# Output projection and z tiles of head groups 1 and 3 with moving operands over two weight chunks

## The edit

The z tiles of head groups 1 and 3 (`JOINED`) become tiles over both weight chunks of the group: per 128 tokens one tile of 512 columns in place of two of 256. At c = 2 PE projects the tiles of tokens 0 and 1, at c = 3 those of tokens 2 and 3. The moving operand is a view with two pieces of 256 columns, one out of each chunk; the high part of the group's second chunk gets a buffer of its own (`EXTRA`), which lies one fixed step behind that of the first. Silu takes 512 columns at once. In the output projection each half becomes 24 matmuls of 512 columns over two chunks; M2 and M3 swap their columns. In the second half for the first 128 tokens the low-part products come behind the others.

```diff
+JOINED = (1, 3)
 fillers(g, c):
-                [("Z", n, cc, 0) for cc in range(CH)], [("Z", n, cc, 1) for cc in range(CH)])[c]
+                [("Z", n, cc, 2) for cc in (0, 1)] if n in JOINED else [("Z", n, cc, 0) for cc in range(CH)],
+                [("Z", n, cc, 2) for cc in (2, 3)] if n in JOINED else [("Z", n, cc, 1) for cc in range(CH)])[c]
 last_tile(chunk):
-        return ("Z", chunk[1], CH - 1, chunk[2])
+        return ("Z", chunk[1], CH - 1, 2 if chunk[1] in JOINED else chunk[2])
+ENDS.update({("Z", g, 1, 2): MIXN[("Z", g, 0)] for g in JOINED})
 RAWS, HIS = 3, 2
-RAW_SLOT, HI_SLOT = [i % RAWS for i in range(len(MIX))], [i % HIS for i in range(len(MIX))]
-RAW_PREV, HI_PREV = [i - RAWS for i in range(len(MIX))], [i - HIS for i in range(len(MIX))]
+EXTRA = HIS + 2
+RAW_SLOT, RAW_PREV = [i % RAWS for i in range(len(MIX))], [i - RAWS for i in range(len(MIX))]
+HI_SLOT, HI_PREV, TURNS = [], [], []
+for i, k in enumerate(MIX):
+    if k[0] == "Z" and k[1] in JOINED and k[2] == 1:
+        HI_SLOT.append(EXTRA)
+        HI_PREV.append(-1)
+    else:
+        HI_SLOT.append(len(TURNS) % HIS)
+        HI_PREV.append(TURNS[-HIS] if len(TURNS) >= HIS else -1)
+        TURNS.append(i)
...
 mix_high(n) on ACT:
+                if MIX[n] == ("Z", 3, 1):
+                    act.wait_ge(y_spilled, 16 * (GR - 2))
 tiles(keys) on ACT:
-                        free_proj(a.activation(zs[key[1] % 2][:, key[2], 256 * key[3]:256 * key[3] + 256],
-                                               pb(key)[:, 0:256], ACT.Silu), key)
+                        cols, wide = (0, 512) if key[3] == 2 else (256 * key[3], 256)
+                        free_proj(a.activation(zs[key[1] % 2][:, key[2], cols:cols + wide],
+                                               pb(key)[:, 0:wide], ACT.Silu), key)
 project(key) on PE:
+                if kind == "Z" and key[3] == 2:
+                    pe.wait_ge(w_low, MIXN[("Z", a, 1)] + 1)
+                    wh, wl = z_cols[a]
+                    ts = slice(key[2] * P, key[2] * P + P)
+                    tile3(key, [(hT_h[:, k, ts], hT_l[:, k, ts], wh[:, :, k, :], wl[:, :, k, :]) for k in range(KD)])
+                    return
 mix_out(c, halves) on PE:
-                    for i in range(2):
...
-                        wh, wl = columns(("M", 2 * h + i), 0, 256)
-                        tile3(("MO", c, h), [(mT_h[:, k, ts], mT_l[:, k, ts], wh[:, k, :], wl[:, k, :]) for k in range(KD)],
-                              slice(256 * i, 256 * i + 256), i == 0, i == 1)
+                    key, first = ("MO", c, h), c == 0 and h == 1
...
+                    pe.wait_ge(w_high if first else w_low, MIXN[("M", 2 * h + 1)] + 1)
+                    wh, wl = mix_cols[h]
...
+                        pe.wait_ge(m_low, k + 1)
+                        t.matmul(ps, mT_h[:, k, ts], wh[:, :, k, :], start=k == 0, stop=False)
+                        if not first:
+                            t.matmul(ps, mT_h[:, k, ts], wl[:, :, 0, k, :], start=False, stop=False)
+                        o = t.matmul(ps, mT_l[:, k, ts], wh[:, :, k, :], start=False, stop=not first and k == KD - 1)
+                    if first:
+                        pe.wait_ge(w_low, MIXN[("M", 2 * h + 1)] + 1)
+                        for k in range(KD):
+                            o = t.matmul(ps, mT_h[:, k, ts], wl[:, :, 0, k, :], start=False, stop=k == KD - 1)
```

More of the change, by code:

```diff
@@ L298, in program @@
         w_lo += [here(f"w_lo{RAWS + i}", [P, 2 * DM], F32R) for i in range(2)]
+        mix_cols, z_cols, split_to = [], {}, {}
+        for n in JOINED:
+            pair = [MIXN[("Z", n, h)] for h in range(2)]
+            low, far = RAW_SLOT[pair[0]], RAW_SLOT[pair[1]] - RAW_SLOT[pair[0]]
+            assert far > 0 and HI_SLOT[pair[1]] == EXTRA
+            top[0] = pj_off + HI_SLOT[pair[0]] * 8 * KB
+            wide_h = here(f"z_h{n}", [P, 2, (arena + 56 * KB - top[0]) // 4], F32R)
+            top[0] = w_off + low * 8 * KB
+            wide_l = here(f"z_l{n}", [P, 2, far, 2 * DM], F32R)
+            wide = [wide_h[:, :, 0:2 * DM], wide_l[:, :, 0, :]]
+            for h in range(2):
+                split_to[pair[h]] = tuple(w[:, h, :] for w in wide)
+            z_cols[n] = [w.rearrange("p s (k f) -> p s k f", k=KD) for w in wide]
+        for m in (0, 1):
+            pair = sorted((MIXN[("M", 2 * m)], MIXN[("M", 2 * m + 1)]), key=lambda n: HI_SLOT[n])
+            his, raws = [HI_SLOT[n] for n in pair], [RAW_SLOT[n] for n in pair]
+            far = raws[1] - raws[0]
+            assert his[1] - his[0] == 1 and far > 0
+            top[0] = (pj_off, hT_off + 2 * 8 * KB)[his[0] // HIS] + his[0] % HIS * 8 * KB
+            wide_h = here(f"mix_h{m}", [P, 2, KD, 256], F32R)
+            top[0] = (w_off, hT_off)[raws[0] // RAWS] + raws[0] % RAWS * 8 * KB
+            wide_l = here(f"mix_l{m}", [P, 2, far, KD, 256], F32R)
+            mix_cols.append((wide_h, wide_l))
+            for s, n in enumerate(pair):
+                split_to[n] = (wide_h[:, s].rearrange("p k f -> p (k f)"), wide_l[:, s, 0].rearrange("p k f -> p (k f)"))
         top[0] = w_off + MIXN[("SO", 3, 1)] % RAWS * 8 * KB
@@ L532, in tb, with high_part, low_part @@
             return bank[2 + TRAN[key] % 6] if key[0] == "h" else tbank[TRAN[key] % 2]
+        def high_part(n):
+            return split_to[n][0] if n in split_to else w_hi[HI_SLOT[n]]
+        def low_part(n):
+            return split_to[n][1] if n in split_to else w_lo[RAW_SLOT[n]]
         def alone(eng):
@@ L587, in load @@
                 elif kind == "M":
-                    sp.dma_start(raw[:, :].rearrange("p (k f) -> p k f", k=KD), wmo_v[:, :, 256 * a:256 * a + 256]
+                    col = 256 * (0, 1, 3, 2)[a]
+                    sp.dma_start(raw[:, :].rearrange("p (k f) -> p k f", k=KD), wmo_v[:, :, col:col + 256]
                                  ).then_inc(w_loaded[slot], 16)
@@ L1545, in _ @@
                 z = zs[gg % 2][:, c, :]
-                for h in range(2):
+                for h in ((2,) if gg in JOINED else range(2)):
                     wait_proj_read(dve, ("Z", gg, c, h))
@@ L1901, in tile, with tile3 @@
                 o.then_inc(proj_done, 1)
-            def tile3(key, parts, cols=slice(0, 512), first=True, last=True):
+            def tile3(key, parts, cols=slice(0, 512)):
                 i = PROJ[key]
-                if i >= 2 and first:
+                if i >= 2:
                     pe.wait_ge(pfree[i % 2], i // 2)
+                ps = pb(key)[:, cols]
+                if key[0] == "Z" and key[3] == 2:
+                    ps = ps.rearrange("p (s f) -> p s f", s=2)
                 for n, (sh, sl, mh, ml) in enumerate(parts):
[L1909 to L1915, removed]
+                    o = t.matmul(ps, sh, mh, start=n == 0, stop=False)
+                    o = t.matmul(ps, sh, ml, start=False, stop=False)
+                    o = t.matmul(ps, sl, mh, start=False, stop=n == len(parts) - 1)
+                o.then_inc(proj_done, 1)
             def split(chunk):
@@ L2067, in mix_out @@
                 for h in halves:
-                    for i in range(2):
-                        if c and h == 0 and i == 1:
+                    key, first = ("MO", c, h), c == 0 and h == 1
+                    i = PROJ[key]
+                    pe.wait_ge(pfree[i % 2], i // 2)
+                    pe.wait_ge(w_high if first else w_low, MIXN[("M", 2 * h + 1)] + 1)
+                    wh, wl = mix_cols[h]
+                    ps = pb(key)[:, :].rearrange("p (s f) -> p s f", s=2)
+                    for k in range(KD):
+                        if k == KD // 2 and c and h == 0:
                             turned_x1(c - 1, 0)
                             turned_x1(c - 1, 1)
-                        if c == CH - 1 and h == 1 and i == 1:
+                        if k == KD // 2 and c == CH - 1 and h == 1:
                             rank(2)
                             turned_x1(c, 0)
-                        wh, wl = columns(("M", 2 * h + i), 0, 256)
-                        tile3(("MO", c, h), [(mT_h[:, k, ts], mT_l[:, k, ts], wh[:, k, :], wl[:, k, :]) for k in range(KD)],
-                              slice(256 * i, 256 * i + 256), i == 0, i == 1)
+                        pe.wait_ge(m_low, k + 1)
[5 more added lines that the diff above has]
+                        pe.wait_ge(w_low, MIXN[("M", 2 * h + 1)] + 1)
+                        for k in range(KD):
+                            o = t.matmul(ps, mT_h[:, k, ts], wl[:, :, 0, k, :], start=False, stop=k == KD - 1)
+                    o.then_inc(proj_done, 1)
             def logits(c):
```

12 lines of the change are left out of this document (6 added, 6 removed).

## The computation

```
proj = h @ w_in
z, xbc, dt_raw, u, gates = split(proj)
y_ssd = ssd_branch(z, xbc, dt_raw, ...)       # scan over 4 head groups x 4 chunks of 128 tokens
y = y * silu(z); per-group rms norm; y_ssd = y @ w_ssd_out
x = x + (g_ssd * y_ssd + g_pool * y_pool) @ w_mix_out
h = rms_norm(x);  x = x + moe_ffn(h)          # router, top 4 of 32 experts
```

## The kernel as it stood

| what | value |
|---|---|
| median of 3 runs | 1830.36 us (1829.19 to 1831.15) |
| the profiled execution's own time | 1818.44 us |
| its span, first to last instruction | 1816.7 us |
| PE busy | 1785.4 us (98%) |
| DVE, ACT, POOL busy | 78%, 65%, 35% |
| mean granted clock of TensorE | 0.999 |

### One profiled run, no edit

One profiled execution on the slowest core, in us unless ns is written; L12 is line 12 of the kernel. 1 busy time (PEld: TensorE's weight loads), 2 busy tenths in 40 slices (PEclk: granted clock), 3 DMA queues, 4 the chain that ended last, 5 costly groups with the idle time before them and its releaser, 6 DMA issues.

```text
span 1816.7 us, 25532 instructions
## 1 busy us (share of the span) xinstructions
PE 1785.4 (98%) x8997; PEld 1481.5 (82%) x8997; DVE 1410.4 (78%) x1028; ACT 1180.1 (65%) x937; POOL 640.5 (35%) x327
## 2 busy tenths in 40 slices
PE   7999999999999999999999999999999999999998
PEld 6888888778889978888888888888888888888886
DVE  4576776663334689899999999989989999999984
ACT  5655565342223577777777777777777777777775
POOL 5223333630000414533543543543453353354110
PEclk9999999999999999999999999999999999999999
DMA  6434443442337299999999999999999999999951
GB/s 189 131 101 105 117 128 99 117 139 77 103 111 293 74 366 386 370 380 382 376 373 382 379 368 387 384 369 378 389 373 380 385 373 370 389 377 367 388 208 47
DMA packets 151817, 504.51 MB, mean 278 GB/s; under 512 B 13706, under 2 KB 74258, under 8 KB 118132
## 3 DMA queue, kind: packets, MB, share of 16 engines
q1 hardware_dynamic: 141652, 478.49, 70.7%
q0 software_dynamic: 10064, 25.23, 6.0%
q10 hardware_dynamic: 48, 0.07, 0.0%
HBM read 489.60 MB, written 22.25 MB: 282 GB/s over the span
## 4 chain that ended last, share of the span: by engine, by line
PE 88%; issue 3%; POOL 3%; ACT 3%; DVE 2%; DMA 1%; SPq 0%; POOLq 0%; DVEq 0%; ACTq 0%
PE gu_ps L2151 25%; PE dn_ps L2166 12%; PE gu_ps L2155 12%; PE gu_ps L1911 7%; PE gu_ps L1913 7%; PE gu_ps L1912 7%; PE dn_ps L2172 6%; PE et_ps L2137 2%; PE dn_ps L2317 1%; PE gu_ps L2317 1%; PE gu_ps L1933 1%; ACT w_hi L928 1%; PE gu_ps L1900 1%; PE et_ps L2032 1%; POOL slot_rows L848 1%
## 5 line engine op out<-in xcount | busy, mean ns | idle before, releaser
L1725 DVE TENSOR_TENSOR split_l<-ring,split_h 128x2048 fp32r<-128x2048 f32 x384 | 867.9, 2287 | 88.4 <-ACT split_h L1196 84.7
L1196 ACT ACTIVATE split_h<-ring 128x2048 fp32r<-128x2048 f32 x384 | 730.3, 1915 | 146.0 <-PE gu_ps L2155 112.9
L2151 PE MATMUL gu_ps<-split_h,xgT_h 128*128 128x512 f32 x992 | 272.8, 397 | 1.3 <-DVE xgT_l L1731 1.3
L2151 PE MATMUL gu_ps<-split_h,xgT_l 128*128 128x512 f32 x992 | 266.0, 390 | 0.0
L2155 PE MATMUL gu_ps<-split_l,xgT_h 128*128 128x512 f32 x992 | 265.9, 390 | 0.0
L836 POOL COPY icur<-slots 96x1 int32 (+1 forms) x31 | 59.0, 1903 | 531.5 <-PE et_ps L2137 531.5
L839 POOL DMA_INDIRECT xg<-h_rows,icur x31 | 225.1, 7260 | 27.2 <-POOL icur L836 27.2
L2155 PEld LDWEIGHTS gu_ps<-split_l,xgT_h 128*128 128x128 f32 x992 | 186.2, 188 | 39.9
L2151 PEld LDWEIGHTS gu_ps<-split_h,xgT_l 128*128 128x128 f32 x992 | 186.2, 188 | 39.9
L2151 PEld LDWEIGHTS gu_ps<-split_h,xgT_h 128*128 128x128 f32 x992 | 181.5, 188 | 43.1 <-issue 8.4
L1379 DVE TENSOR_TENSOR w_lo<-w_raw,w_hi 128x2048 fp32r<-128x2048 f32 (+1 forms) x45 | 104.1, 2313 | 129.7 <-ACT w_hi L928 123.9
(11 more groups left out here) (363 smaller groups left out, 2769.4 us busy)
## 6 DMA issues: line engine op xcount, KB each, us to landing
ring<-in_w_gate_up SPq DMA_DIRECT2D x256, 1024.0 KB, 7.7
ring<-in_w_down SPq DMA_DIRECT2D x128, 1024.0 KB, 8.8
w_raw<-in_w_in SPq DMA_DIRECT2D x28, 1024.0 KB, 5.9
arow<-acum_rows POOLq DMA_DIRECT2D x16, 512.0 KB, 6.6
w_raw<-in_w_ssd_out SPq DMA_DIRECT2D x8, 1024.0 KB, 5.7
w_raw<-in_w_in SPq DMA_DIRECT2D x9, 512.0 KB, 6.5
w_raw<-in_w_mix_out SPq DMA_DIRECT2D x4, 1024.0 KB, 8.7
wpg<-in_w_ple_gate SPq DMA_DIRECT2D x2, 2048.0 KB, 19.5
```

Of the source, the lines that this page charges most:

```text
L1196: a.activation(split_h[s % SPLIT][:, :], ring[s % RING][:, :], ACT.Copy).then_inc(hi_done, 1)
L1725: v.tensor_tensor(split_l[s % SPLIT][:, :], ring[s % RING][:, :], split_h[s % SPLIT][:, :].bitcast(F32), ALU.subtract).then_inc(lo_done, 1)
L2151: t.matmul(gu_ps[:, b * 512:b * 512 + 512], x[:, k, :], split_h[s][:, b * 512:b * 512 + 512], start=False, stop=False)
```

## Measured

Change in run time: +0.79%.

| | before | after |
|---|---|---|
| median of 4 runs each, same chip | 1829.78 us (1828.44 to 1831.15) | 1844.76 us (1842.60 to 1847.11) |
| ratio after / before | | 1.0079, interval 1.0066 to 1.0092 |
| the profiled execution: own time, span | 1818.44 us, 1816.7 us | 1845.07 us, 1843.3 us |

The change costs 15.0 us, or 0.8%. In the code after, PE's split tiles stand on L1961 to L1963, its transposes on L1982, the output projection on L2138 to L2141, the z copy of ACT on L1003, `mix_high` on L976, the copies of `xs_tok` on L1116, `mix_low` on L1428.

What follows compares the result with a forecast made beforehand. The prediction took PE, busy for 98% of the span, as the bound. Late load with z tiles +14.5, projection -2.4 and slow clock +4.6 made +16.7 us on the median 1830.36, so 1847 us, range 1839 to 1853.

Steps and rivals of the forecast that it cites:

- The late load: Joined groups' end: X(2, 1) and U1 load late, ACT's `xs_tok` copies wait, PE stalls; +14.5 us for two groups.
- z tiles: Joined groups in the scan: -1.25 wide matmuls, -0.55 bank waits, +2.1 waiting for the second low part; +0.3 us per group.
- Two pieces in one moving operand: Wide z and projection matmuls: two separated pieces of 256 columns taken to cost nothing extra, 0.227 us per matmul.
- The rival of slow pieces: Wide z and projection matmuls: 0.240 us apart or more, losing the savings; 1851.4 us, chance 0.08.
- The projection: Output projection: -1.9 us from 144 pairs becoming wide, -0.55 from a wait for the last low slice; -2.4 us.
- The slow clock: After PE's two long idle times: it restarts at the slow pace, 2.3 us each, +4.6 us.
- The rival without it: After the two load stalls: PE comes back at full pace; +12.1, so 1842.5 us, chance 0.20.
- the sum: Whole kernel: +14.5 - 2.4 + 4.6 = +16.7 us, added to the median of 1830.36 us.

Runs made afterwards that it cites:

- split_behind_copies: The changed kernel, but ACT copies `xs_tok` and `b_tok` before making the late chunk's high part, and DVE makes its low part ahead of `y_norm`; 1824.93 us, ratio 0.9987.
- own_raw_two_chunks: z_only, but chunks X(2, 1) and U1 get a raw buffer of their own, so their loads come early; 1831.93 us, ratio 1.0021 to the kernel before.
- z_only: The changed kernel with the output projection as before, so only the z tiles of groups 1 and 3 are wide; 1850.52 us, ratio 1.0122 to the kernel before.
- before_again: The kernel before, unchanged, profiled once more; 1826.95 us, beside a median of 1828.08 us for its runs.

## Looking back

### Why the prediction came out as it did, step by step

- **The late load** was the large term and is shown. Issue at 155.3 (predicted 156.2; the run was 1.07 us ahead there), 8.5 us to landing (8.1), first copy +7.7 us (+7.3), PE's wait 7.5 (7.3), and the same in group 3. Taking away only what stands behind the wait (split_behind_copies) or only the lateness (own_raw_two_chunks, beside z_only) takes away 17.7 and 18.2 us, clock included; the prediction has 14.5 - 0.6 + 4.6 = 18.5 for this.
- **z tiles**: predicted +0.3 a group, with 2.0 us of waiting for the second low part; measured +0.4 and, by the matmuls' starts, 2.0.
- **Two pieces in one moving operand** cost nothing: 0.227 us apart like contiguous 512 columns in the earlier trace rows. The rival of slow pieces falls. By the Trainium skill's distance (TensorE: Matmul & The Clock Gate, "Back-to-back issue gap") the 192 pairs of the projection would save an estimated 0.5 us, and with the wait for `mT_l` 1.0; the stage became 2.7 shorter, so here the measured distances decide.
- **The projection**: predicted -2.4 up to the expert rows, measured -2.4 (54.59 against 56.96 us). Alone it gave -6.2 in the medians; the profiles have 1.4 us of the rest in the idle place behind it, and don't place all of it. No step of mine has that place, as the profile I read lacked the idle time: the projection alone was worth more than twice its term. In the whole change's own profile this extra gain isn't seen (24.47 us there).
- **The slow clock** is the term that was mis-sized: predicted 2.3 us a place, 4.6 in all. In the trace twelve transposes and the two products of `cT` and `bT` took 3.00 us where they took 1.97, in both groups, and in group 1 the X tile behind them 0.4 more: 1.4 us and 1.0, or 2.4 in all. The step that was off is the length of the slow stretch: the 2.3 was set from the kernel's first tile, where it was taken as 6.2 us of work, and here it is 4 us in group 1 and 3 in group 3. Filling the wait with matmuls gave 1.3 and 1.2 by the rows and 1.9 together by the medians. The mechanism is shown: with PE idle the granted clock is 0.50 behind the wait, with PE busy it is 1.00. The rival without it, 1842.5, is as near to the measured time as the forecast of 1847; only the rows tell them apart, and they speak for the forecast's mechanism. That the trace never shows a slow stretch after a warm one, which the prediction counts for this rival, held for the one profile it read: before_again has one behind the projection. The Trainium skill (the same page, "Part 1: The HAM clock gate") has an idle TensorE put back to 1.2 GHz; the 0.50 after 7.48 us agrees.
- **By place**: up to the projection +17.7 (predicted 14.5 + 4.6 = 19.1), 8.9 of it by group 1 and 8.7 by group 3. The clock's term was 2.2 us too dear, and the z tiles with the late load were 0.9 too cheap (7.7 us a group, where the prediction has 7.3 and 7.2); that the errors have opposite signs is luck. The projection has -2.7 by its last matmul; behind it there are +1.3 and +1.9 in the profiles, which the medians don't show. The first profile of before lay 11.9 us under the median for a reason outside the change, so adding the sum to the median was the right base.

### What to carry to other kernels

When two chunks are consumed together, both their buffers live until the last consumer. Look for the load that takes the freed buffer, when it is issued, and what stands behind its wait on the same engine: here some 5 us saved in the matmuls brought a loss of some 18, and moving that one wait behind the copies gave all of it back. And compare a profiled execution with the median first: if they differ, an idle place may be missing from, or extra in, the profile you read, and a change near it can be worth more or less than its rows say.

### What the runs showed of the hardware that I had not expected

- After an idle time of 7.5 us TensorE works at a granted clock of 0.50 for 3 to 4 us, and the two places cost 1.4 and 1.0 us by the rows, which the run that filled the gap bears out. The length varies: in z_only the same place of group 3 cost 2.2 us.
- Between the projection's end and the first gate_up matmul ACT, DVE or both stand for 6.9 to 9.0 us in all, with no releaser in the profile, and TensorE's clock falls there too. Twelve of thirteen profiles have it; the first of before doesn't. Not explained.
